# Token-wise mixer projections as pairs of 512-column units, with three edits of order in the same kernel

## The chip, the cores and the metric

The kernel runs on one core of a Trainium2 chip. The metric is the device time of one execution in microseconds, the median of three runs. Engines are called by their names: TensorE (PE, with PEld for its weight loads), VectorE (DVE), ScalarE (ACT), GpSimd (POOL), SyncE (SP, which issues the weight transfers).

## The reference, cut to what matters

Two blocks of two layers each work on 256 tokens of width 1024, in fp32. The first block has a feed-forward part, an attention (in layer 0 a mixer of global and window attention, in layer 1 a neighbourhood attention), an attention to a memory, and another feed-forward part. The second block has a mixer and a convolved feed-forward part per layer. The change touches the mixer of the second block, in both layers, and the order of weight preparation in the first attention:

```python
def _mixer(h, w_in, ...):
    p = h @ w_in
    (qkv, z, beta_r, a_r, hq, hf_fwd, hf_bwd, hi, hgate, gate_dn, gate_hg) = _split(p, IN_SIZES)
    ...
    o_f = _gated_delta_rule(q, k, v, beta[0], g[0])
    ...
    o_dn = _gated_rmsnorm(o_dn, z ..., dn_norm)
    ...
    outs.append((_to_heads(kk, HG_HEADS), _to_heads(logf, HG_HEADS)))
    o_hf = _hgrn2_scan(qh, outs[0][0], ih, outs[0][1])
    ...
    merged = (jax.nn.sigmoid(gate_dn) * (o_dn @ w_branch_dn)
              + jax.nn.sigmoid(gate_hg) * (o_hg @ w_branch_hg))
    return merged @ w_out
```

`hi` and `z` are products of the 256 normed tokens with 1024 x 512 slices of `w_in`. The delta rule needs the inverse of a unit lower triangular matrix per chunk of 64 tokens, head and direction (`triangular_solve`).

## The kernel before, in words

**Weights.** All weights come as one stream of units of 128 x 2048 fp32 (1 MB) through a ring of three slots. SyncE starts the transfer of unit u+3 when unit u has been used (`unit_used`). Each matmul in fp32 accuracy is made of three products of a high and a low part (`THREE`, high x high, high x low, low x high). So each half of a unit, 128 x 1024, is first copied by ScalarE to its high part (`split_half`, line 1492) and then turned by VectorE into its low part (line 2026). `feed(u)` on either engine prepares both halves of unit u+2; ScalarE's first half waits for the transfer and for the first half of unit u (`half_used`), the second half for unit u's end. Both engines have one order of instructions, written out by hand, in which these preparations stand between the other work.

**Matmuls.** `features` (line 804) gives an output with features on the partitions, in matmuls of 256 columns. `tokens` (line 830) gives one with tokens on the partitions: a unit holds 256 columns of the weight over the whole contraction of 1024, in 48 matmuls of 256 columns (line 839), with the token block stationary and the weight moving. It opens both halves of the unit at its start. `to_acc` (line 846) has the same kind of stationary block and 512 columns (line 859). Outputs go to four banks used in turn (`open_tile` waits until the bank's tile of four before has been taken). `keep_busy` (line 785) multiplies constants into a bank or accumulator that nobody reads; each of its products leaves two matmul records.

**The linear mixer** (`mixer2`, TensorE from line 1193, ScalarE from 1786, VectorE from 2605). First come the projections, in the order of `PROJECTED`, with `hi`, `hz` and then `z` as two `tokens` units each; `square_sums` and `decay_sums` stand between `hz` and `z`. ScalarE takes `hi` by a copy and `hz` and `z` with Silu. For z it prepares the unit two further on, takes tile 0, prepares the next, takes tile 1.

Then nine levels k = 0 to 8 follow. At each, VectorE makes arguments two levels ahead (`args`, lines 2574 and 2576), ScalarE an exponential (`level_exp`, line 1821), GpSimd a product with the queries (line 2964), and TensorE the level's score blocks, with the matmuls of the eight gate units between them. VectorE gathers each level's blocks with a mask (line 2589). The near blocks, 16 x 16 parts of the triangular inverse, are set up by `near_start` on VectorE (lines 2688 to 2694: eight masked copies and a subtraction, each waiting for the one before) at k = 2, ahead of the second gate half. From k = 3 on they are solved row by row: `near_row` on TensorE (line 1260) and `near_step` on VectorE (lines 2702 and 2703) wait for one another.

**The doubling** (TensorE from line 1307). From blocks of 16 the inverse grows to 32, 64 and 128. In each of the first two steps, `products` (line 1315, 64 x 64 matmuls) for two groups, then, when ScalarE has copied them, `corrections` (line 1330, 64 x 32 matmuls) for two groups, which VectorE subtracts (line 2752) before the next products. After the last step come state products (line 1180) and the branch matmuls (line 1416).

**The first attention** (`score_max`, `prob_norm`, `take_turned` on VectorE, loop at line 2392; `exps` on ScalarE, line 1580; scores at line 993, transposes at 1008, values at 1021). Groups g of two heads go through scores, maxima, exponentials, norms, transposes and values in turn, with key/value units of the memory (line 839) and output units between. VectorE prepares two weight halves at g = 1 (unit `kv` 4's feed, which splits the first output unit) and two at g = 4.

Of the kernel before, what the change touches and what calls it, by code (L numbers as in the profile page):

```python
# [30 lines left out]
ACT = mybir.ActivationFunctionType  # L31
AX_X = mybir.AxisListType.X

P = 128
# [58 lines left out]
class Plan:  # L93
# [107 lines left out]
    def stages(self):  # L201
# [64 lines left out]
        for l in range(DEPTH):  # L266
            self.from_chip(("rms", 2 * l), 4)
            self.operand(("rms", 2 * l))
            for name, j in PROJECTED:
                self.from_units((name, l, j), 1)  # L270
                if (name, j) == ("hf", 3):
                    self.from_chip(("ba", l), 1)
                if (name, j) == ("hq", 0):
                    self.from_chip(("ba_T", l), 1)
                if (name, j) == ("hz", 1):
                    self.from_chip(("l2", l), 4)
                    self.from_chip(("gcum", l), 1)
# [57 lines left out]


def pack_rows(w):

    n = w.shape[0] // 256
    return w.reshape(n, 2, P, D).transpose(0, 2, 1, 3).reshape(n, P, UW)  # L340
# [19 lines left out]
def weight_stream(a):  # L360
# [32 lines left out]
    for l in range(DEPTH):  # L393
        w = a["w_in_2"][l]


        f, t = pack_features(w[:, 2064:3600]), pack_tokens(w[:, 3600:4624])
        packed = {"hq": f[0:2], "hf": f[2:6], "hi": t[0:2], "hz": t[2:4],
                  "qkv": pack_features(w[:, 0:1536]), "z": pack_tokens(w[:, 1536:2048])}
        out += [packed[name][j:j + 1] for name, j in PROJECTED]  # L400
        out.append(pack_features(w[:, 4624:6672]))
        out.append(pack_branch(a["w_branch_hg_2"][l]))
        out.append(pack_branch(a["w_branch_dn_2"][l]))
        out.append(pack_rows(a["w_out_2"][l]))
        up = a["w_up_2"][l]
        out += pack_ffn(up[:, :FF], up[:, FF:], a["w_down_2"][l])
# [89 lines left out]
def build(nc, weights, x_in, mem_in, consts, cols, ln_g_rows, ln_b_rows, gains, sink, rpb, hmask_in, wba_in, decay_rows, final_norm,  # L496
          out):
    plan = Plan()
    with ExitStack() as ctx:
# [270 lines left out]
        def _(pe):  # L770
# [59 lines left out]
            def tokens(u, t, x_set=None, x2=x2):  # L830
# [13 lines left out]
                j.then_inc(sems["unit_used"], 1)  # L844

            def to_acc(u, src, at, first, last, more=0):

# [345 lines left out]
            def mixer2(l):  # L1193
# [77 lines left out]
                project("hq", 1)  # L1271
                for name in ("hi", "hz"):
                    for j in range(2):
                        project(name, j)
                square_sums()
                decay_sums()
                for j in range(2):
                    project("z", j)

# [59 lines left out]
                for v in range(NEAR, LEVELS - 1):  # L1339
                    for p in range(2):  # L1340
                        for j in (2 * p, 2 * p + 1):

                            pe.wait_ge(*taken(T[("W0", l)] + j if v == NEAR else T[("Z", l, v - 1)] + j))
                        products(v, p)
                    for p in range(2):
                        for j in (2 * p, 2 * p + 1):
                            pe.wait_ge(*taken(T[("Y", l, v)] + j))
                        corrections(v, p)
                pe.wait_ge(sems["hg_out"], l + 1)
                for j in range(2):  # L1350
# [88 lines left out]
        def _(act):  # L1439
# [346 lines left out]
            def mixer2(l):  # L1786
# [87 lines left out]
                for j in range(2):  # L1874
                    feed_one("hi", j)
                    if j == 0:
                        silu_qkv(5)
                    take(T[("hi", l, j)], tok2(hi, j))
                act.wait_ge(sems["qkv_silu"], 6 * l + 4)
# [14 lines left out]
                for j in range(2):  # L1894
                    feed_one("z", j)
                    silu_tokens(T[("z", l, j)], tok2(zs, j))

# [111 lines left out]
        def _(dve):  # L2009
# [382 lines left out]
            for g in range(8 + 2):  # L2392
# [8 lines left out]
                if 1 <= g < 9:  # L2401
                    prob_norm(0, g - 1)
                if g in (1, 4):
                    feed(plan.unit[("kv", 0, 4 + (g - 1) // 3)])
                if g in (6, 9):
# [199 lines left out]
            def mixer2(l):  # L2605
# [100 lines left out]
                for k in range(LEVELS + 2):  # L2706
# [5 lines left out]
                    for g, half in GATE_AT[k]:  # L2712
                        if half == 1 and k == 2:
                            near_start()
# [316 lines left out]
```

## Time and profile before

| | us |
|---|---|
| median of 3 runs | 2211.44 |
| lowest and highest run | 2208.44, 2211.46 |
| profiled execution | 2214.87 |
| its span, first to last instruction | 2212.7 |
| TensorE busy | 2150.1 |
| VectorE busy | 1610.5 |
| ScalarE busy | 1165.7 |

The profile is one execution. Busy times are those in which an engine had an instruction in work; matmuls are pipelined, so that a busy TensorE may still be slower or faster than another busy TensorE. How fast it is shows in the distance from one matmul's start to the next. The mean granted TensorE clock of the execution is 0.992 of full speed.

### The profile page before, as it was taken

The page shows a single profiled execution, that of the slowest core. Times are in us where ns is not written, and L with a number is a line of the kernel's source. Part 1 is how long each engine was busy: PE and PEld are TensorE (multiplying, and loading weights), DVE is VectorE, ACT ScalarE, POOL GpSimd, SP SyncE. Part 2 cuts the span into 40 slices and gives each one's busy share as a digit, 9 for nine tenths or more (in the row PEclk, how much of TensorE's full clock was granted, in tenths as well). Part 3 has the DMA queues.
Part 4 walks back from the last instruction along what each step waited for, and adds up shares of the span by engine and source line. Part 5 has one row for each costly group of instructions (what it writes and reads, how often), then busy time and mean ns, then how long its engine had stood idle before and what let it go on. Part 6 is the DMA issues. An engine that isn't in the chain of part 4 may idle for free.

```text
span 2212.7 us, 36861 instructions
## 1 busy us (share of the span) xinstructions
PE 2150.1 (97%) x14104; PEld 1914.6 (87%) x14104; DVE 1610.5 (73%) x2572; ACT 1165.7 (53%) x1857; POOL 103.8 (5%) x93
## 2 busy tenths in 40 slices
PE   8999999999999999999999999999999999999998
PEld 7888969888888898797888988888888988998887
DVE  6668767766886685577666787777878787767877
ACT  5445455544454455554444477445445477535444
POOL 0000000000400000000000103200000003100000
PEclk9999999999999999999999999999999999989999
DMA  7554514455555544344555343214555443214553
GB/s 279 190 190 157 188 58 172 140 205 201 211 207 190 190 174 170 115 172 149 190 189 190 138 153 115 96 51 160 190 190 190 153 153 115 77 58 169 191 189 145
DMA packets 51848, 357.19 MB, mean 161 GB/s; under 512 B 6032, under 2 KB 6672, under 8 KB 10256
## 3 DMA queue, kind: packets, MB, share of 16 engines
q1 hardware_dynamic: 47360, 342.54, 43.2%
q0 software_dynamic: 3088, 10.71, 1.5%
q10 hardware_dynamic: 1280, 2.24, 0.3%
q8 instruction: 87, 1.43, 0.2%
q14 instruction: 33, 0.27, 0.0%
HBM read 354.42 MB, written 1.05 MB: 161 GB/s over the span
## 4 chain that ended last, share of the span: by engine, by line
PE 79%; DVE 9%; ACT 7%; DMA 3%; issue 2%; SPq 0%; DVEq 0%; ACTq 0%
PE tile L825 21%; PE acc L859 20%; PE tile L827 11%; PE tile L813 10%; PE tile L839 6%; DMA ring<-weights 3%; DVE ring_lo L2026 2%; ACT w_hi L1492 2%; PE tile L1416 2%; PE tile L1180 2%; PE tile L1021 1%; PE tile L993 1%; PE tile L1330 1%; PE tile L1008 1%; DVE work L2692 1%
## 5 line engine op out<-in xcount | busy, mean ns | idle before, releaser
L2026 DVE TENSOR_TENSOR ring_lo<-ring,w_hi 128x1024 fp32r<-128x1024 f32 x648 | 785.7, 1233 | 431.8 <-ACT w_hi L1492 428.8
L1492 ACT ACTIVATE w_hi<-ring 128x1024 fp32r<-128x1024 f32 x648 | 657.3, 1054 | 705.0 <-DMA ring<-weights 531.5
L825 PE MATMUL tile<-xT_parts,w_hi 128*128 128x512 f32 x2112 | 529.3, 392 | 3.5 <-DVE ring_lo L2026 2.3
L825 PEld LDWEIGHTS tile<-xT_parts,w_hi 128*128 128x128 f32 x2112 | 382.5, 189 | 78.0 <-DVE ring_lo L2026 2.5
L813 PE MATMUL tile<-xT_parts,w_hi 128*128 128x256 f32 x1792 | 328.1, 285 | 5.4 <-DVE ring_lo L2026 2.9
L827 PEld LDWEIGHTS tile<-xT_parts,ring_lo 128*128 128x128 f32 x2112 | 288.1, 190 | 20.6
L827 PE MATMUL tile<-xT_parts,ring_lo 128*128 128x256 f32 x2112 | 294.5, 282 | 0.0
L813 PEld LDWEIGHTS tile<-xT_parts,w_hi 128*128 128x128 f32 x1792 | 279.1, 192 | 10.4 <-issue 5.4
L813 PE MATMUL tile<-xT_parts,ring_lo 128*128 128x256 f32 x896 | 253.4, 283 | 0.0
L859 PE MATMUL acc<-w_hi,hidden_hi 128*128 128x512 f32 x528 | 206.5, 391 | 2.0 <-DVE hidden_lo L2068 2.0
L859 PE MATMUL acc<-w_hi,hidden_lo 128*128 128x512 f32 x528 | 206.2, 391 | 0.0
L859 PE MATMUL acc<-ring_lo,hidden_hi 128*128 128x512 f32 x528 | 205.4, 389 | 0.0
L813 PEld LDWEIGHTS tile<-xT_parts,ring_lo 128*128 128x128 f32 x896 | 171.7, 192 | 0.0
L839 PE MATMUL tile<-w_hi,xT_parts 128*128 128x256 f32 x704 | 127.7, 284 | 7.3 <-ACT work L1781 3.2
L859 PE MATMUL acc<-w_hi,xT_parts 128*128 128x512 f32 x384 | 121.0, 396 | 1.1 <-DVE xT_parts L2017 1.1
L859 PEld LDWEIGHTS acc<-w_hi,hidden_hi 128*128 128x128 f32 x528 | 99.4, 188 | 21.9 <-DVE hidden_lo L2068 2.8
L859 PEld LDWEIGHTS acc<-ring_lo,hidden_hi 128*128 128x128 f32 x528 | 99.1, 188 | 21.1
L839 PEld LDWEIGHTS tile<-w_hi,xT_parts 128*128 128x128 f32 x704 | 109.7, 192 | 8.5 <-issue 5.0
L859 PEld LDWEIGHTS acc<-w_hi,hidden_lo 128*128 128x128 f32 x528 | 99.4, 188 | 18.2
L1452 ACT ACTIVATE work<-tile 128x512 f32<-128x512 f32 (+3 forms) x163 | 88.4, 561 | 38.5 <-PE tile L1180 14.6
L839 PE MATMUL tile<-ring_lo,xT_parts 128*128 128x256 f32 x352 | 99.6, 283 | 0.0
L859 PEld LDWEIGHTS acc<-w_hi,xT_parts 128*128 128x128 f32 x384 | 71.7, 188 | 17.8 <-issue 1.7
(296 smaller groups left out, 2804.3 us busy)
## 6 DMA issues: line engine op xcount, KB each, us to landing
ring<-weights SPq DMA_DIRECT2D x324, 1024.0 KB, 4.8
work<-ln_g_rows POOLq DMA_DIRECT2D x8, 512.0 KB, 5.9
work<-ln_b_rows POOLq DMA_DIRECT2D x8, 512.0 KB, 6.9
work<-rpb POOLq DMA_DIRECT2D x8, 219.0 KB, 6.0
x<-x_in SPq DMA_DIRECT2D x1, 1024.0 KB, 5.8
work<-mem_in ACTq DMA_DIRECT2D x1, 1024.0 KB, 6.8
out<-x SPq DMA_DIRECT2D x2, 512.0 KB, 2.6
const<-consts SPq DMA_DIRECT2D x1, 672.0 KB, 14.5
```

What stands on the lines that cost most here:

```text
L813: j = mm(ps[:, f * S:(f + 1) * S], w[a][:, k, :], x2[b][:, k, :], start=(k == 0 and i == 0), stop=(k == KT - 1 and i == 2))
L825: mm(ps[:, :], high[:, k, :], xT_parts[:, :, k, :], start=(k == 0), stop=False)
L827: j = mm(ps[:, 0:S], low[:, k, :], xT_hi[:, k, :], start=False, stop=(k == KT - 1))
L839: j = mm(ps[:, tt * 256:(tt + 1) * 256], x2[b][:, k, tt * P:(tt + 1) * P], w[k // 4][a][:, k % 4, :], start=(k == 0 and i == 0), stop=(k = ...
L859: j = mm(acc[b][:, :], src[d][:, at + k, (b // 2) * P:(b // 2 + 1) * P], w[k][c][:, 0, (b % 2) * 512:(b % 2 + 1) * 512], start=(first and ...
L993: i = mm(ps[:, tt * S:(tt + 1) * S], qs[m][:, tt * P:(tt + 1) * P], ks[m], start=(m == 0), stop=(m == len(qs) - 1))
L1008: i = nc.tensor.transpose(ps[:, st * S + tt * P:st * S + (tt + 1) * P], prob[:, e % 6, tt, st * P:(st + 1) * P], ident)
L1180: i = mm(part(ps[:, h * P:(h + 1) * P]), lhsT(h), rhs(h), start=True, stop=True)
L1416: i = mm(ps[:, f * S:(f + 1) * S], w[c][:, k, f * P:(f + 1) * P], x2[d][:, 2 * q0 + k, :], start=(k + p == 0), stop=(k == 3 and p == 2))
L1452: A(dst, ps[:, :] if src is None else src(ps), ACT.Copy, scale=scale).then_inc(tile_taken[t % NB], 1)
L1492: A(high_of(u, h), half_of(ring, u, h), ACT.Copy).then_inc(sems["w_hi"], 1)
L2026: V.tensor_tensor(half_of(ring_lo, u, h), half_of(ring, u, h), high_of(u, h).bitcast(F32), ALU.subtract).then_inc(sems["w_lo"], 1)
```

## The change

`hi` and `z` are each packed as two units that hold all 512 columns over half of the contraction (`pack_wide`). `tokens_wide` opens both output tiles, one for each block of 128 tokens, and runs 24 matmuls of 512 columns per unit; it opens one half of a unit at a time and reports it used when it is through. Both tiles are ready only at the end of the second unit, so ScalarE prepares both following units before it takes the two tiles. In the doubling, `keep_busy` is called ahead of the wait for the first correction and behind each group of corrections, with two products each. In the first attention, VectorE's two halves at g = 1 move to the ends of g = 2 and g = 3, one each. At k = 2, `near_start` moves on VectorE from ahead of the second gate half to ahead of the first: before `args` of level 4 and before a weight half.

```diff
--- before.py
+++ after.py
@@ -268,6 +268,9 @@
             self.operand(("rms", 2 * l))
             for name, j in PROJECTED:
                 self.from_units((name, l, j), 1)
+                if j == 1 and name in ("hi", "z"):
+                    for t in range(2):
+                        self.ready[self.tile[(name, l, t)]] = ("unit_used", self.units)
                 if (name, j) == ("hf", 3):
                     self.from_chip(("ba", l), 1)
                 if (name, j) == ("hq", 0):
@@ -334,6 +337,11 @@
     return w.reshape(KT, P, c, 256).transpose(2, 1, 0, 3).reshape(c, P, UW)
 
 
+def pack_wide(w):
+
+    return w.reshape(2, 4, P, 512).transpose(0, 2, 1, 3).reshape(2, P, 2048)
+
+
 def pack_rows(w):
 
     n = w.shape[0] // 256
@@ -395,8 +403,8 @@
 
 
         f, t = pack_features(w[:, 2064:3600]), pack_tokens(w[:, 3600:4624])
-        packed = {"hq": f[0:2], "hf": f[2:6], "hi": t[0:2], "hz": t[2:4],
-                  "qkv": pack_features(w[:, 0:1536]), "z": pack_tokens(w[:, 1536:2048])}
+        packed = {"hq": f[0:2], "hf": f[2:6], "hi": pack_wide(w[:, 3600:4112]), "hz": t[2:4],
+                  "qkv": pack_features(w[:, 0:1536]), "z": pack_wide(w[:, 1536:2048])}
         out += [packed[name][j:j + 1] for name, j in PROJECTED]
         out.append(pack_features(w[:, 4624:6672]))
         out.append(pack_branch(a["w_branch_hg_2"][l]))
@@ -843,6 +851,19 @@
                             j.then_inc(sems["half_used"], 1)
                 j.then_inc(sems["unit_used"], 1)
 
+            def tokens_wide(u, t):
+
+                ps = [open_tile(t + tt) for tt in range(TT)]
+                for j in range(2):
+                    for h in range(2):
+                        w = open_half(u + j, h, 2)
+                        for k in range(2):
+                            for tt in range(TT):
+                                for i, (c, d) in enumerate(THREE):
+                                    m = mm(ps[tt][:, :], x2[d][:, 4 * j + 2 * h + k, tt * P:(tt + 1) * P], w[c][:, k, :],
+                                           start=(j + h + k + i == 0), stop=(j + h + k == 3 and i == 2))
+                        m.then_inc(sems["unit_used" if h else "half_used"], 1)
+
             def to_acc(u, src, at, first, last, more=0):
 
 
@@ -1269,13 +1290,12 @@
                 small_turned(l)
                 project("qkv", 5)
                 project("hq", 1)
-                for name in ("hi", "hz"):
-                    for j in range(2):
-                        project(name, j)
+                tokens_wide(U[("hi", l, 0)], T[("hi", l, 0)])
+                for j in range(2):
+                    project("hz", j)
                 square_sums()
                 decay_sums()
-                for j in range(2):
-                    project("z", j)
+                tokens_wide(U[("z", l, 0)], T[("z", l, 0)])
 
                 pe.wait_ge(sems["spread"], NEAR_STEPS)
                 rows = iter(range(1, NEAR_STEPS + 1))
@@ -1344,8 +1364,11 @@
                         products(v, p)
                     for p in range(2):
                         for j in (2 * p, 2 * p + 1):
+                            if j == 0:
+                                keep_busy(acc[3][:, 0:S], 2)
                             pe.wait_ge(*taken(T[("Y", l, v)] + j))
                         corrections(v, p)
+                        keep_busy(acc[3][:, 0:S], 2)
                 pe.wait_ge(sems["hg_out"], l + 1)
                 for j in range(2):
                     turn4(T[("hg_T", l)] + j, lambda b: hz[:, b % 2, hd(2 * j + b // 2)])
@@ -1875,7 +1898,8 @@
                     feed_one("hi", j)
                     if j == 0:
                         silu_qkv(5)
-                    take(T[("hi", l, j)], tok2(hi, j))
+                for j in range(2):
+                    take(T[("hi", l, j)], hi[:, j, :])
                 act.wait_ge(sems["qkv_silu"], 6 * l + 4)
                 for j in range(4):
                     A(pair(l2s, j), pair(qkvT, j), ACT.Square).then_inc(sems["l2_sq"], 1)
@@ -1893,7 +1917,8 @@
                     A(pair(l2s, j), pair(l2s, j), ACT.Exp, scale=-0.5).then_inc(sems["l2_inv"], 1)
                 for j in range(2):
                     feed_one("z", j)
-                    silu_tokens(T[("z", l, j)], tok2(zs, j))
+                for j in range(2):
+                    take_func(T[("z", l, j)], zs[:, j, :], ACT.Silu)
 
                 def prepare(k):
                     if k == 0:
@@ -2400,8 +2425,10 @@
                     take_turned(0, g - 2, 1)
                 if 1 <= g < 9:
                     prob_norm(0, g - 1)
-                if g in (1, 4):
-                    feed(plan.unit[("kv", 0, 4 + (g - 1) // 3)])
+                if g in (2, 3):
+                    feed(plan.unit[("kv", 0, 4)], halves=(g - 2,))
+                if g == 4:
+                    feed(plan.unit[("kv", 0, 5)])
                 if g in (6, 9):
                     feed(plan.unit[("out", 0, (g - 6) // 3)])
             split_out(0, 2)
@@ -2710,7 +2737,7 @@
                         near_step(next(rows))
                     prepare(k)
                     for g, half in GATE_AT[k]:
-                        if half == 1 and k == 2:
+                        if half == 0 and k == 2:
                             near_start()
                         if (g, half) in NEAR_AFTER_HALF:
                             near_step(next(rows))
```

## Rows read from the trace of the kernel before

**Rows 1.** Page, part 1: busy time, share of the span, instructions of each engine.
```profile
PE 2150.1 (97%) x14104; PEld 1914.6 (87%) x14104; DVE 1610.5 (73%) x2572; ACT 1165.7 (53%) x1857; POOL 103.8 (5%) x93
```

**Rows 2.** Windows: stretch, its us, engines' busy us (instructions), granted clock, DMA.
```profile
280.52:287.35 6.83, 6.83 (x25) 4.36 (x23) 3.68 (x11) 3.41 (x12) 0.00 (x0) 0.51 0.00 0
1435.12:1469.34 34.22, 30.41 (x574) 28.92 (x573) 24.99 (x65) 17.54 (x27) 0.00 (x0) 1.00 0.01 3
1923.92:1965.21 41.29, 40.28 (x573) 38.89 (x573) 24.98 (x65) 17.87 (x27) 0.00 (x0) 0.71 0.01 2
1929.16:1953.05 23.89, 23.70 (x325) 22.86 (x323) 14.96 (x41) 11.20 (x13) 0.00 (x0) 0.50 0.01 2
```

**Rows 3.** Windows of lines 839 (256 columns) and 859 (512) alone.
```profile
1304.06:1327.16 23.10, 23.10 (x192) 23.05 (x192) 1.00 0.49 179
...
1547.90:1553.37 5.47, 5.47 (x24) 4.33 (x24) 1.00 0.54 192
```

**Rows 4.** Timeline: start, us, engine line op, tiles, count [idle before <-releaser]; first gate.
```profile
1349.59 0.47 PE L813 MATMUL tile<-xT_parts,w_hi 128*128 128x256 f32 x2 [0.27 <-ACT work L1452]
```

**Rows 5.** Timeline of ACT around z, layer 0.
```profile
1339.32 1.28 ACT L1794 ACT_TABLE_LOAD   x1
1340.62 0.60 ACT L1794 ACTIVATE work<-tile 128x512 f32<-128x512 f32 x1
1343.25 2.01 ACT L1492 ACTIVATE w_hi<-ring 128x1024 fp32r<-128x1024 f32 x2 [2.04 <-DMA ring<-weights]
...
1345.76 1.28 ACT L1821 ACT_TABLE_LOAD   x1
1347.05 1.91 ACT L1821 ACTIVATE work<-work 128x2048 f32<-128x2048 f32 x1
```

**Rows 6.** Timeline of DVE at levels 2 and 3, layer 0.
```profile
1374.03 1.22 DVE L2574 TENSOR_TENSOR work<-work 128x1024 f32<-128x1024 f32 x1 [0.17 <-DVE work L2675]
...
1377.44 5.89 DVE L2692 COPY_PREDICATED work<-hmask,work 128x256 f32<-128x256 uint8 x8
...
1386.20 1.22 DVE L2574 TENSOR_TENSOR work<-work 128x1024 f32<-128x1024 f32 x1
```

**Rows 7.** Timeline of PE, near rows of levels 3 and 4, layer 0.
```profile
1383.61 0.41 PE L1260 MATMUL acc<-work,spread_own 128*128 128x32 f32 x2 [1.85 <-DVE work L2694]
...
1390.12 0.43 PE L1260 MATMUL acc<-work,spread_own 128*128 128x64 f32 x2 [1.13 <-DVE work L2703]
```

**Rows 8.** Timeline of POOL, layer 0.
```profile
1380.13 2.42 POOL L2964 TENSOR_TENSOR work<-work 128x1024 f32<-128x1024 f32 x1 [6.92 <-ACT work L1821]
```

**Rows 9.** Line 2692, both layers: count, ns min/median/max, first and last start, form.
```profile
L2692 DVE COPY_PREDICATED work<-hmask,work x16: 440/456/2482, 1377.4 to 1871.7; 128x256 f32<-128x256 uint8 x16
```

**Rows 10.** Windows of line 788 alone: 21 constant products in a row.
```profile
1213.02:1222.24 9.22, 9.22 (x42) 7.78 (x41) 1.00 0.33 114
```

**Rows 11.** Timeline of PE in the doubling, layer 0.
```profile
1437.70 3.92 PE L1330 MATMUL tile<-work 64*64 64x32 f32 x128 [0.50 <-ACT work L1955]
...
1443.31 1.15 PE L1315 MATMUL tile<-work 64*64 64x64 f32 x32 [0.72 <-DVE work L2752]
```

**Rows 12.** Timeline of DVE in the first attention.
```profile
275.89 2.36 DVE L2026 TENSOR_TENSOR ring_lo<-ring,w_hi 128x1024 fp32r<-128x1024 f32 x2
278.16 1.28 DVE L2254 TENSOR_REDUCE nmx<-tile 128x2 f32<-128x512 f32 x2
...
281.40 0.69 DVE L2254 TENSOR_REDUCE nmx<-tile 128x2 f32<-128x512 f32 x1
```

**Rows 13.** Timeline of ACT in the first attention.
```profile
278.88 0.47 ACT L1580 ACTIVATE work<-tile,nmx 128x256 f32<-128x256 f32 x1 [2.98 <-DVE nmx L2254]
```

**Rows 14.** Timeline of PE in the first attention.
```profile
279.95 2.98 PE L993 MATMUL tile<-work 64*128 64x256 f32 x8 [2.24 <-ACT work L1580]
...
285.72 1.94 PE L1021 MATMUL tile<-work 128*64 128x256 f32 x8
...
290.00 0.36 PE L839 MATMUL tile<-w_hi,mem_hi 128*128 128x256 f32 x1
```

## The prediction

> **What bounds the kernel now.** I read the page's busy times first: TensorE is busy 97% of the span, so an edit pays where it shortens TensorE's own work or an idle stretch of TensorE [rows 1]. Next, the granted clock by stretch: it is 1.00 almost everywhere, but two stretches show the lower of the two levels, 1.2 GHz: 6.8 us in the first attention, and 23.9 us in the doubling of the second linear layer [rows 2]. The two linear layers run the same instructions, so the same stretch is timed at both levels: from the first product to the first branch matmul it takes 34.2 us in layer 0 at clock 1.00 and 41.3 us in layer 1 at mean clock 0.71 [rows 2]. The lower clock costs 7.1 us there. Then I went to each edited place, to see on which engine TensorE's next wait ends.
>
> **Part 1: the wide projections.** What matters is the step from one matmul to the next, not one instruction's modelled length. 192 matmuls of 256 columns take 23.10 us, 120.3 ns each; 24 of 512 columns, with the same kind of stationary block, take 5.47 us, 227.9 ns each [rows 3]. One wide matmul replaces two narrow ones and saves 2 x 120.3 - 227.9 = 12.7 ns. "hi" and "z" have 48 such pairs each, in two layers: 192 x 12.7 ns = 2.4 us, 0.61 us for each projection.
>
> Does it reach the end? For "hi" the next chains (square sums, ScalarE's logarithm, decay sums) hang on TensorE, so z starts 0.61 us earlier. Behind z it is otherwise. TensorE starts the first gate only when ScalarE has taken level 0's tile [rows 4], and ScalarE takes it after the first level's exponential. ScalarE's order before: halves of gate 0, table load for Silu, Silu of z0, halves of gate 1 (which waited for the weight transfer), Silu of z1, table load, exponential [rows 5]. After, both units are split first, then come load, both Silus, load, exponential: the first load (1.28 us) and the first Silu (0.60) stood in the wait for the transfer, and now stand behind it. The transfer itself follows the end of z0, whose ring slot it fills; it comes earlier by 0.61 + 0.30 = 0.91 us. From gate 1's split to the exponential it was 1347.05 - 1343.25 = 3.80 us [rows 5]; it becomes 3.80 + 1.28 + 0.60 - 0.1 of overlap = 5.58. So the exponential, and with it the first gate, starts 5.58 - 3.80 - 0.91 = 0.87 us later than before. ScalarE has no idle time in the next 20 us to give it back. The saving of part 1 is eaten: 0.9 us lost in each layer. Bounds: 1.2 gained (ScalarE is no bound after all) and 1.3 lost (the transfer does not come earlier at all) in each layer.
>
> The rows show the exponential starting within 0.02 us of the end of its load [rows 5]. The Trainium skill ("ScalarE: Activation LUTs", What ACT_TABLE_LOAD costs) puts a switch of tables at 1.28 us and another 1.38 us of drain. The trace agrees with the first and shows no second; by the page, the sum below would be 2 x 1.38 = 2.8 us worse.
>
> **Part 2: the near blocks first.** At k = 2 VectorE ran arguments (1374.03, two of 1.22 us), a weight half, then the near blocks [rows 6]; TensorE's first near row waited 1.85 us for them [rows 7]. The eight copies take 5.89 us [rows 6]. GpSimd's product ran from 1380.13 for 2.42 us in the middle of them [rows 8], and one copy of the eight lasted 2.48 us where the median is 0.46 [rows 9]. Moved up, the near blocks run while GpSimd is idle: 2.0 us less. They end near 1378.2. The level-4 arguments end 4.1 us later than before, near 1380.6; ScalarE's exponential (1.91 [rows 5]) and GpSimd's product follow, 1382.5 to 1384.9, in time for TensorE's level 4, after which the third near row waited until 1390.12 [rows 7]. But VectorE, 2.0 us ahead, reaches the next arguments (1386.20 before [rows 6]) near 1384.2, while GpSimd works; they wait to 1384.9 and lose some 0.9 us with restart. The second near step, which ends that wait of 1.13 us [rows 7], comes 2.0 - 0.9 = 1.1 us earlier. No DMA is issued in what moves; the weight half that is moved back feeds a gate one level later. Bounds: 0 and 2.0 gained in each layer.
>
> That VectorE and GpSimd exclude each other is what the Trainium skill says ("SBUF — State Buffer", Who interferes with whom): a VectorE instruction with two SBUF inputs and a reading GpSimd instruction block one another whole, and the order of issue decides who waits. That rule speaks against the edit's full worth: the block moves, it does not vanish. Without it the gain would be 2.0.
>
> Parts 1 and 2 lie in one chain: 0.9 - 1.1 = 0.2 us gained per layer, 0.4 in all.
>
> **Part 3: the constants in the doubling.** For each of two steps, two constant products ahead of the first correction and two behind each group: 12 per layer. 21 of them, back to back, took 9.22 us (42 records): 0.44 us each [rows 10]; 5.3 us per layer. They cover waits of 0.50 and 0.72 us [rows 11] and, an estimate, some 0.2 us at the next step: 1.4 us. Behind each, VectorE's subtractions and ScalarE's copies start later by what has been added, and the sigmoid that TensorE later waits for hangs on the last of them. So 3.9 us per layer come on the path at full clock. They go to a free accumulator and to no queue. In layer 0 that is a loss of 3.9. In layer 1 the dense products stand where only small matmuls and gaps stood before the fall; I take it that the clock holds: 34.2 + 3.9 = 38.1 against 41.3, 3.2 gained. Together 0.7 lost. Bounds per layer: 2.5 and 5.3 for the constants.
>
> **Part 4: the attention's weight halves.** At g = 1 VectorE splits a unit for 2.36 us before the maxima of g = 2 (278.16) [rows 12]; ScalarE's exponentials wait 2.98 us for the maxima [rows 13], and TensorE 2.24 us, from 277.71, for the tile [rows 14]. The clock falls 0.57 us after that wait ends, and for 6.8 us [rows 2]. With the split moved on, the maxima start at 275.89 and TensorE finds its tile. From the maxima of g = 2 to those of g = 3 it was 281.40 - 278.16 = 3.24 us [rows 12]; a half split of 1.2 us comes between, so the latter start at 275.89 + 3.24 + 1.2 = 280.3. One reduction (0.69) and two exponentials (0.47 each) later, near 282.1, TensorE starts the values, 285.72 before [rows 14], after a new wait of some 1.6 us (its work from 277.71 ends near 280.5). From the values to the next key unit it was 290.00 - 285.72 = 4.28 us, 1.63 of them at half clock [rows 2, 14]; 3.6 at full clock give 285.7: 4.3 us gained, 2.2 of them the wait and the rest the clock. Bounds: 1.5 and 4.5. The split unit belongs to an output projection two units later.
>
> **Sum.** The profiled execution took 2214.87 us (2212.7 span and 2.2 around it): 2214.9 - 0.4 + 0.7 - 4.3 = 2210.9. It stands 3.4 us above the median (2211.44), and the three runs differ by 3.0. In this trace the stretches at low clock make some 9 us, so I put part of that distance down to runs that lose less clock, which the change can't give back, and carry over half of it, 1.7 us: forecast 2209.2 us, 0.1% below the median. What a measurement of this kernel can tell from no change is about 0.2%, 4.4 us.
>
> **Rivals.** (a) *ScalarE does not eat part 1*: the transfer comes earlier, or the Silu load does. For it: the 2 us of waiting before gate 1's split [rows 5]. Then the first gate comes 1.2 us earlier in each layer instead of 0.9 later, 4.2 in all: 2205.0.
> (b) *The clock falls in the attention all the same*, at the new wait of 1.6 us. Only the old wait goes: 2.2 instead of 4.3, so 2211.3.
> (c) *The slower side: the timed runs keep their clock in layer 1's doubling already.* Layer 0 did, with the same instructions [rows 2]. Then the constants cost 3.9 us twice with nothing back. With 2.2 from the attention and 0.4 from parts 1 and 2 that is 7.8 - 2.6 = 5.2 slower than the median: 2216.6. It decides if the median run before shows no fall there; against it stands the trace.
> (d) *The constants do not hold the clock*, so part 3 does not do its work: at half clock 12 of them cost 10.5 us in layer 1, some 9 on the path, instead of a gain of 3.2: 2221.
>
> **Chances.** Forecast 0.45; (a) 0.2; (b) 0.15; (c) 0.13; (d) 0.07. The forecast's own range, from the bounds of parts 1 to 4, is 2205.5 to 2213. The range that takes in (a) and (b) and the edge of (c) is 2204 to 2215. Faster by over 0.2% (below 2207.0): most of (a) and a quarter of the forecast, 0.32. Slower by over 0.2% (above 2215.9): (d) and over half of (c), 0.14. Within: 0.54.
>
> **What would show it.** Part 1: 48 matmuls of 512 columns at 228 ns for each projection, and a first gate that waits for ScalarE some 2 us instead of 0.27. Part 2: no wait before the first near row, copies that take 3.9 us, a slow argument subtraction beside GpSimd, and a wait before the second and third near row. Part 3: clock 1.00 in both doublings and about 38 us for each stretch of [rows 2]. Part 4: no wait of 2.24 us, and clock 1.00 around 280 us. A first gate that starts earlier than before, a layer-0 stretch below 36 us, or a clock that falls in either doubling would prove me wrong.

## The result and the profile after

The changed kernel takes 2216.91 us (median of 8 runs, 2213.79 to 2218.45); eight runs of the kernel before had a median of 2209.25 us (2208.14 to 2213.09). The ratio is 1.0030, with a 95% interval of 1.0021 to 1.0039: 6.6 us slower, between 4.6 and 8.6 (the two medians lie 7.7 apart). The forecast was 2209.2 with a range of 2204 to 2215; the time lies above the range, and within 0.3 us of the 2216.6 that rival (c), the slower side, gave.

Yet the profiled executions stand almost level: 2215.36 us after (span 2213.2), 2214.87 before. That is the first clue. The profiled execution of before lies above all eight of its timed runs; that of after lies amid its own.

The profile after, by stretch: the windows view with the columns of [rows 2], for the first attention, the two doublings (first product to first branch matmul), 3.5 us behind the start of layer 1's first gate, and 3.4 us near the start of the kernel.

```profile
277.00:292.00 15.00, 14.16 (x96) 11.55 (x95) 13.15 (x40) 8.49 (x33) 0.00 (x0) 1.00 0.09 37
1432.88:1472.12 39.24, 36.60 (x598) 33.06 (x597) 24.98 (x65) 17.54 (x27) 0.00 (x0) 1.00 0.01 2
1926.47:1965.71 39.24, 36.61 (x598) 33.07 (x597) 24.99 (x65) 17.53 (x27) 0.00 (x0) 1.00 0.01 3
...
1842.90:1846.40 3.50, 3.50 (x19) 3.50 (x18) 0.00 (x0) 3.38 (x12) 2.75 (x2) 0.51 0.02 5
...
13.39:16.80 3.41, 3.41 (x13) 2.93 (x12) 3.26 (x4) 1.91 (x2) 0.00 (x0) 0.50 0.99 410
```

The attention and both doublings run at clock 1.00 now. A doubling takes 39.24 us in either layer, where it took 34.22 at full clock and 41.29 with the fall [rows 2]: 5.0 us more in layer 0, 2.1 less in layer 1.

TensorE's timeline after, at the places of [rows 4], [rows 7] and [rows 14], and the constants in the doubling (columns as in [rows 4]):

```profile
283.90 1.09 PE L1042 MATMUL tile<-work 128*64 128x256 f32 x8 [0.84 <-ACT work L1603]
...
1344.40 2.05 PE L1201 MATMUL tile<-const,small 128*128 128x128 f32 x16
1348.69 0.47 PE L821 MATMUL tile<-xT_parts,w_hi 128*128 128x256 f32 x2 [2.24 <-ACT work L1475]
...
1380.71 0.30 PE L1281 MATMUL acc<-work,spread_own 128*128 128x32 f32 x2
...
1387.86 0.43 PE L1281 MATMUL acc<-work,spread_own 128*128 128x64 f32 x2 [1.65 <-DVE work L2730]
...
1434.89 1.13 PE L796 MATMUL acc<-const 128*128 128x256 f32 x4
1435.95 2.06 PE L1350 MATMUL tile<-work 64*64 64x32 f32 x64
1437.93 1.13 PE L796 MATMUL acc<-const 128*128 128x256 f32 x4
1438.99 2.06 PE L1350 MATMUL tile<-work 64*64 64x32 f32 x64
```

The wait of 2.24 us for the attention's exponentials [rows 14] has become one of 0.84 us ahead of the values. The first gate waits 2.24 us for ScalarE where it waited 0.27 [rows 4]. The wait of 1.85 us at the first near row [rows 7] is gone, and the third near row waits 1.65 where it waited 1.13. In the doubling TensorE waits nowhere between products and corrections: a pair of constants stands there, and from its start to the next matmul pass 1.06 us.

Set against each other place by place, with starts of the same instruction in both profiles: the changed kernel lags by 1.8 us ahead of the attention (it spent 3.4 us at half clock in its first 17 us, a part that the change does not touch), leads by 2.3 behind it, by 1.9 just ahead of layer 0's hi, by 0.9 at its first gate, by 2.3 at its third near row, and lags by 2.8 behind its doubling. In layer 1 the lag is 2.8 just ahead of hi, 3.8 at the first gate, 2.5 at the third near row and 0.5 behind the doubling. So part 4 gave 4.1 us, parts 1 and 2 together some 0.3 in each layer, and part 3 cost 5.0 in layer 0 and gave 2.1 in layer 1. Every size but that of part 3 is near the forecast's. What the two profiles can't show is which clock the timed runs before had in layer 1's doubling, and that is what the experiments ask first.

### The profile page after: what moved, and what is told of

It is laid out like the page before. It is cut to its first block, busy times and chain, and to the rows that moved or that the text cites. A ratio compares the mean times of both kernels' runs of the same rounds, so it can differ in the third digit from the quotient of the medians.

```text
span 2213.2 us, 36569 instructions
## 1 busy us (share of the span) xinstructions
PE 2151.5 (97%) x13960; PEld 1905.5 (86%) x13960; DVE 1607.7 (73%) x2572; ACT 1165.1 (53%) x1857; POOL 103.3 (5%) x93
## 3 DMA queue, kind: packets, MB, share of 16 engines
q10 hardware_dynamic: 1280, 2.24, 0.3%
## 4 chain that ended last, share of the span: by engine, by line
PE 78%; DVE 9%; ACT 7%; DMA 4%; issue 2%; SPq 0%; DVEq 0%; ACTq 0%
PE tile L833 21%; PE acc L880 20%; PE tile L835 11%; PE tile L821 10%; PE tile L847 5%; DMA ring<-weights 3%; DVE ring_lo L2051 3%; ACT w_hi L1515 2%; PE tile L1439 2%; PE tile L863 2%; PE tile L1201 1%; PE tile L1042 1%; PE tile L1014 1%; PE acc L796 1%; PE tile L1350 1%
## 5 line engine op out<-in xcount | busy, mean ns | idle before, releaser
L847 PE MATMUL tile<-w_hi,xT_parts 128*128 128x256 f32 x448 | 81.2, 284 | 4.1 <-DVE nmx L2290 2.9
L880 PE MATMUL acc<-ring_lo,xT_parts 128*128 128x512 f32 x192 | 74.8, 390 | 0.0
L1538 ACT ACTIVATE hidden<-work 128x256 f32<-128x256 f32 x44 | 18.4, 418 | 106.7 <-DVE work L2534 106.7
```

Source lines behind the costliest of these rows:

```text
L847: j = mm(ps[:, tt * 256:(tt + 1) * 256], x2[b][:, k, tt * P:(tt + 1) * P], w[k // 4][a][:, k % 4, :], start=(k == 0 and i == 0), stop=(k = ...
L880: j = mm(acc[b][:, :], src[d][:, at + k, (b // 2) * P:(b // 2 + 1) * P], w[k][c][:, 0, (b % 2) * 512:(b % 2 + 1) * 512], start=(first and ...
```

## Experiments

Ratios are to runs of the kernel before on the same chip and in the same batch (median 2209.9 us of 27 runs in the first batch, 2210.5 of 33 in the second, 2210.9 of 17 in the third), with 95% intervals. A ratio times that median gives the microseconds.

**The kernel before, unchanged.** No edit.

> The kernel before, unchanged, timed against itself and profiled a second time. Theory A (most executions of before keep their clock in layer 1's doubling, and the profiled one was an exception): ratio 1.000; the second profile shows the stretch of 34.2 us in both layers at clock 1.00 and a span some 7 us shorter than 2212.7, and the mean clock of most timed runs is 0.995 or more. Theory B (the fall to half clock there is the rule, as in the first profile): ratio 1.000 too, but the second profile shows some 41 us at a mean clock near 0.71 in layer 1, and the mean clock of most runs is near 0.992.

Ratio 1.0005 (0.9994 to 1.0016). The second profile, windows view of the attention and the two doublings:

```profile
270.00:300.00 30.00, 27.76 (x184) 21.62 (x184) 20.28 (x58) 17.28 (x51) 0.00 (x0) 0.94 0.20 71
...
1435.12:1469.88 34.76, 30.40 (x574) 28.91 (x573) 24.99 (x65) 17.54 (x27) 0.00 (x0) 1.00 0.01 3
1924.51:1958.74 34.23, 30.42 (x574) 28.85 (x573) 24.98 (x65) 17.54 (x27) 0.00 (x0) 1.00 0.01 2
```

The attention loses some of its clock again (0.94 over 30 us). Layer 1's doubling holds it and takes 34.23 us; the span is 2206.3 against 2212.7. The runs of the three batches list a mean clock each: of 88 timed runs of the kernel before, this one's among them, 76 are at 0.995 or above and 5 at 0.992 or below, as the profiled one was. Those 5 take 2215.0 to 2218.4 us. Theory A holds: the fall in [rows 2] is an exception, by this count some 1 run in 18, and the profile had caught one. A mean clock does not say where a fall stood, but even all runs at 0.994 or below are only 12 of the 88. (The eight runs of before beside the changed kernel list no clock; that they kept it, too, is inferred.)

**The constants alone**, on the kernel before:

```diff
                         for j in (2 * p, 2 * p + 1):
+                            if j == 0:
+                                keep_busy(acc[3][:, 0:S], 2)
                             pe.wait_ge(*taken(T[("Y", l, v)] + j))
                         corrections(v, p)
+                        keep_busy(acc[3][:, 0:S], 2)
```

> The kernel before with only the constant products of part 3. In the profile after, layer 0's doubling stretch rose from 34.2 to 39.2 us. Theory A: both layers pay 5.0 us and nothing comes back: 10.0 us slower, about 2219. Theory B: layer 1 goes from 41.3 to 39.2 us, so 5.0 - 2.1 = 2.9 us slower, about 2212. By the forecast's sum it was 0.7 us slower.

Ratio 1.0051 (1.0037 to 1.0064, five runs): 11.3 us slower, between 8.2 and 14.1. Theory A's 10.0 lies in the interval, theory B's 2.9 and the forecast's 0.7 do not. Both doublings take the same 39.24 us as in the changed kernel:

```profile
1438.45:1477.69 39.24, 36.61 (x598) 33.06 (x597) 24.98 (x65) 17.55 (x27) 0.00 (x0) 1.00 0.01 2
1932.28:1971.52 39.24, 36.60 (x598) 33.06 (x597) 24.99 (x65) 17.55 (x27) 0.00 (x0) 1.00 0.01 3
```

**The changed kernel without the constants**: the diff above, taken out again.

> The changed kernel without the constant products (parts 1, 2 and 4 stay). Theory A: 10.0 us less than the changed kernel, 2207; against before that is 0.6 from parts 1 and 2 and 2.2 to 4.3 from part 4, so 2204.5 to 2207, faster than before. Theory B: 2.9 us less than the changed kernel, 2214, still slower than before.

Median 2203.73, ratio 0.9979 (0.9970 to 0.9988): 4.6 us faster than before, and 13.2 less than the changed kernel's median in another batch. By the two ratios, 1.0030 and 0.9979, the constants make 0.0051 of the time, as they did alone. The sign of the whole change hangs on part 3.

**The attention's halves alone**, on the kernel before:

```diff
-                if g in (1, 4):
-                    feed(plan.unit[("kv", 0, 4 + (g - 1) // 3)])
+                if g in (2, 3):
+                    feed(plan.unit[("kv", 0, 4)], halves=(g - 2,))
+                if g == 4:
+                    feed(plan.unit[("kv", 0, 5)])
```

> The kernel before with only part 4 (the split of the attention's weight halves moved on). Theory A: the wait of 2.24 us goes, with or without a fall of the clock before: 2.2 us faster where runs of before keep their clock here, 4.3 where it falls, so 2205 to 2207. Theory B, which needs another cost for the 7.7 us: nothing gained or slower, 2209 or more, with a new wait in the attention.

Ratio 0.9984 (0.9975 to 0.9993): 3.5 us faster. Its profile happens to hold the other layer's fall: here layer 0's doubling loses the clock and layer 1's keeps it.

```profile
1433.76:1475.06 41.30, 40.28 (x574) 38.86 (x573) 24.98 (x65) 17.88 (x27) 0.00 (x0) 0.71 0.01 2
1930.06:1964.26 34.20, 30.41 (x574) 28.80 (x573) 24.98 (x65) 17.66 (x27) 0.00 (x0) 1.00 0.01 3
```

So it is not layer 1 that does it. Nine of the profiles are of kernels without any of the constants: of their 18 doublings 3 took 41.3 us, 2 took 36.3, and 13 took 34.2 to 34.9. The three long falls stand in three of nine profiled executions, more often than the 5 in 88 timed runs would suggest; why is not shown.

**The wide projections alone**: the changed kernel without parts 2, 3 and 4 (the edits of the other experiments, undone).

> The kernel before with only part 1 (hi and z wide). The forecast's step: TensorE saves 1.2 us per layer, ScalarE's Silu pair behind the transfer loses it, and the first gate starts 0.9 us later (1.0 in the profile after); 1.7 to 2 us slower, about 2211.5, with an idle stretch of TensorE of some 2.2 us ahead of the first gate in each layer. Rival (a): ScalarE is no bound, 2.4 us faster, about 2207.5.

Ratio 1.0009 (1.0000 to 1.0019): 2.0 us slower, between 0 and 4.2. TensorE's timeline at the first gate:

```profile
1348.05 0.35 PE L821 MATMUL tile<-xT_parts,w_hi 128*128 128x256 f32 x1 [2.23 <-ACT work L1472]
```

Rival (a), 2.4 us faster, is out: part 1 by itself does not pay here.

**The near blocks first, alone**, on the kernel before:

```diff
-                        if half == 1 and k == 2:
+                        if half == 0 and k == 2:
                             near_start()
```

> The kernel before with only part 2 (near blocks ahead of the arguments). The forecast's step: 2.0 us gained at the first near row and 0.9 given back by the next arguments beside GpSimd, 1.1 per layer, 2.2 in all; the profile after showed 1.3 per layer, 2.7 in all: 2207 to 2208. If nothing is given back, 4 us, 2206; if the arguments that move back hold up the gates, nothing gained.

Ratio 0.9996 (0.9983 to 1.0010): 0.9 us faster, anything from 3.8 faster to 2.2 slower. Three of its twelve runs had a mean clock of 0.990 or 0.991 and took over 2215 us, which widens the interval; the total decides nothing. The trace shows what was expected, no wait at the first near row and 1.65 us at the third:

```profile
1384.42 0.30 PE L1260 MATMUL acc<-work,spread_own 128*128 128x32 f32 x2
...
1391.58 0.32 PE L1260 MATMUL acc<-work,spread_own 128*128 128x64 f32 x1 [1.65 <-DVE work L2703]
```

**The Silu table loaded early**, on the changed kernel without constants:

```diff
-                for j in range(2):
-                    feed_one("z", j)
+                feed_one("z", 0)
+                nc.scalar.preload_act_table_set("silu_and_others")
+                feed_one("z", 1)
```

> The changed kernel without the constants, and with ScalarE's table for Silu loaded ahead of gate 1's halves, in its wait for the transfer. If ScalarE's chain between the transfer and the exponential holds up the first gate: the 1.28 us of the load leave it in each layer, the idle stretch of TensorE ahead of the first gate falls from 2.2 to about 1.0 us, 2.6 us less than without constants, some 2201. If VectorE or the near rows are the bound behind it, the stretch falls but the end stays within 1 us of 2203.7.

ScalarE's timeline, and then TensorE's at the first gate:

```profile
1338.82 1.28 ACT L1916 ACT_TABLE_LOAD   x1
1342.76 2.00 ACT L1512 ACTIVATE w_hi<-ring 128x1024 fp32r<-128x1024 f32 x2 [2.66 <-DMA ring<-weights]
1344.67 1.07 ACT L1801 ACTIVATE work<-tile 128x512 f32<-128x512 f32 x2
1345.75 1.28 ACT L1841 ACT_TABLE_LOAD   x1
1347.05 1.91 ACT L1841 ACTIVATE work<-work 128x2048 f32<-128x2048 f32 x1
...
1349.59 0.36 PE L821 MATMUL tile<-xT_parts,w_hi 128*128 128x256 f32 x1 [1.09 <-ACT work L1472]
```

The load stands in the wait for the transfer, and the first gate's wait falls from 2.24 to 1.09 us: the chain on ScalarE is what the gate waits for. Ratio 0.9971 (0.9960 to 0.9981), 6.4 us faster than before; the gain over the kernel without constants (0.9979) is inside both intervals, so by the runs the expected 2.6 us can't be told from nothing. The median of 2203.98 is what the other case named, within 1 us of 2203.7.

**z narrow again**, hi wide, no constants: `z` packed with `pack_tokens`, projected with `project("z", j)` and taken with `silu_tokens` behind each half, as before.

> The changed kernel without the constants, and with z as narrow units again (hi stays wide). If ScalarE's order behind z loses what the wide form saves: TensorE gives back 0.6 us per layer, and the first gate's idle stretch falls from 2.2 to 0.3 us: 1.3 us less per layer, 2.7 in all against the kernel without constants, some 2201. If ScalarE is no bound, 1.2 us more than it: 2205.

```profile
1344.21 0.36 PE L821 MATMUL tile<-xT_parts,w_hi 128*128 128x256 f32 x1 [0.22 <-ACT work L1473]
```

The first gate's wait is back at 0.22 us. Ratio 0.9974 (0.9962 to 0.9987), 5.7 us faster than before; again not told apart from 0.9979. The median of 2204.37 is nearer the other case's 2205 than 2201.

**Only the constants ahead of the first corrections**: of the diff above the `if j == 0` lines alone, 4 of 12 per layer.

> The kernel before with only the constants ahead of the first corrections (two in each of the two steps, 4 of the 12). If a pair costs the 1.06 us by which a group steps in the profile after, and covers only the wait that stood at its own place: 1.06 - 0.50 at the first step and 0.5 to 1.06 at the second, so a stretch of 35.3 to 35.8 us where it was 34.2, at full clock. If the forecast's 0.44 us for one and 0.50 of cover held: 34.2 + 0.38 + 0.88 at most, so 35.0 to 35.5.

```profile
1434.87:1470.68 35.81, 33.85 (x582) 31.85 (x581) 24.99 (x65) 17.55 (x27) 0.00 (x0) 0.95 0.01 3
1925.65:1961.42 35.77, 32.46 (x582) 30.19 (x581) 24.98 (x65) 17.55 (x27) 0.00 (x0) 1.00 0.01 3
```

At full clock (layer 1) 35.77 us, 1.6 more than 34.2: two pairs of 1.06 less the one wait of 0.50. The forecast's 35.5 at most is missed. This kernel has a single execution, of 2211.11 us, so only its trace is read.

**The constants doubled**: `keep_busy(acc[3][:, 0:S], 4)` at both places of the changed kernel.

> The changed kernel with twice the constants: four at each of the six places of a layer instead of two. If one costs 0.53 us wherever it stands and nothing is left to cover, the stretch grows from 39.2 by 12 x 0.53 = 6.4 to 45.6 us; if one in a longer run costs the forecast's 0.44 us, by 5.3 to 44.5 us, and the loss of the first two of each group is in their start; if waits are still being covered, by less than 5.

The windows of both doublings, then one group of constants and the corrections behind it on TensorE's timeline:

```profile
1432.48:1476.90 44.42, 43.13 (x622) 39.00 (x621) 24.98 (x65) 17.54 (x27) 0.00 (x0) 0.96 0.01 2
1931.31:1975.73 44.42, 41.78 (x622) 37.63 (x621) 24.99 (x65) 17.54 (x27) 0.00 (x0) 1.00 0.01 3
```

```profile
1434.49 1.99 PE L796 MATMUL acc<-const 128*128 128x256 f32 x8
1436.41 2.06 PE L1350 MATMUL tile<-work 64*64 64x32 f32 x64
```

The stretch grows by 5.2 us to 44.42, as the middle case said. A group of four steps in 1.92 us, a pair in 1.06: two more cost 0.86, 0.43 each, and a group has 0.20 us of its own. The single execution took 2225.31 us.

**The second near step early**, on the kernel with z narrow:

```diff
-                        if (g, half) in NEAR_AFTER_HALF:
+                        if (g, half) in NEAR_AFTER_HALF and (g, half) != (3, 1):
                             near_step(next(rows))
                         if half == 0 and k < LEVELS - 1:
                             args(l, k + 2)
+                        if (g, half) == (3, 0):
+                            near_step(next(rows))
```

> The changed kernel without the constants, with z narrow, and with VectorE's second near step ahead of the weight half that stood before it. If that half (1.2 us) is what the third near row waits for, TensorE's idle stretch of 1.65 us there falls to 0.5 and the end comes 2.4 us earlier in all than with z narrow alone (0.9974 of before): about 0.9963 of before, 2201 to 2202. If GpSimd's block on the arguments sets it, or the half is needed at once, nothing is gained: 0.9974.

```profile
1384.21 0.43 PE L1281 MATMUL acc<-work,spread_own 128*128 128x64 f32 x2 [0.52 <-DVE work L2727]
1384.48 2.00 PE L1201 MATMUL tile<-work 128*128 128x128 f32 x16
1387.21 0.48 PE L821 MATMUL tile<-xT_parts,w_hi 128*128 128x256 f32 x2 [0.73 <-DVE work L2613]
```

The third near row's wait falls to 0.52 as expected, and a new wait of 0.73 us stands behind it, for the selection (line 2613) that VectorE runs behind the moved-back halves. Of 1.13 us gained 0.73 are given back. Ratio 0.9973 (0.9962 to 0.9985): no difference to z narrow (0.9974).

**The same stretch in every profile.** The totals can't tell these orders apart, but the traces can, up to the doubling. From the start of the square sums (512 columns, line 1227 before) to the doubling's first product (line 1315 before), TensorE's timelines give, in us:

| profile | layer 0 | layer 1 |
|---|---|---|
| before | 108.0 | 107.8 |
| before, second profile | 108.1 | 108.0 |
| wide projections alone | 109.7 | 109.6 |
| near blocks alone | 106.8 | 106.6 |
| without constants (parts 1, 2, 4) | 108.2 | 108.4 |
| the same, Silu table early | 107.0 | 107.0 |
| the same, z narrow | 106.6 | 106.6 |
| z narrow, second near step early | 106.4 | 106.4 |

Profiles with the same order in this stretch differ by up to 0.3 us. So, by the means of the rows, part 1 loses some 1.7 us here in each layer, from which its saving ahead of the square sums, 0.65, comes off; part 2 gains 1.3. Over the kernel without constants, the early table gains 1.3 and z narrow 1.7. What ScalarE held up at the first gate does reach the doubling. How much of that reaches the end, the timed runs do not resolve.

## Why the prediction was wrong

**The step that failed is part 3 in layer 1:** "In layer 1 the dense products stand where only small matmuls and gaps stood before the fall; I take it that the clock holds", 3.2 gained. The clock does hold, but in the timed runs there was nothing to win: 5 of 88 show the mean clock that goes with such a fall. The stretch of 41.3 us, from which the 3.2 were counted, is 34.2 to 34.9 in 13 doublings of 18, so layer 1 pays for the constants as layer 0 does. The forecast's 0.7 us for part 3 was 10.0 by the traces and 11.3 by the runs. The sum took one execution's exception for the rule. What spoke against it stood in the text: layer 0 with the same instructions was at 1.00, the execution was 3.4 us above the median, and rival (c) drew the conclusion. The sum took off only "half of it, 1.7 us", and kept as a gain the 3.2 that a run without the fall can't give. The signs named for part 3 came true (clock 1.00, about 38 us for each stretch); they ask about the profile after, and none asks about the timed runs before, which rival (c) had named as what decides.

Rival (c) had the mechanism, and its 0.13 was too little. That it hit the time within 0.3 us is in part luck: it priced the change at 5.2 us, with 3.9 per layer where 5.0 were measured, and counted from a median of 2211.44 where the eight runs beside the changed kernel had 2209.25.

**Part 3's size was off as well.** Forecast 5.3 us less 1.4 of cover, 3.9 per layer; measured 39.24 - 34.20 = 5.0. The unit of 0.44 us from a row of 21 [rows 10] is right for one more constant (0.43), but six groups per layer each pay 0.20 us on top: 12 x 0.43 + 6 x 0.20 = 6.4. That is the term that was too small. The 1.4 us of cover was about right. TensorE's timeline behind the last corrections of layer 0, before and after:

```profile
1449.53 2.05 PE L1360 MATMUL tile<-work 64*64 64x64 f32 x32 [0.17 <-DVE work L2752]
1451.79 0.27 PE L1367 MATMUL tile<-work 64*64 64x64 f32 x1 [0.21 <-ACT work L1452]
```

```profile
1452.08 2.07 PE L1383 MATMUL tile<-work 64*64 64x64 f32 x32
1454.58 0.27 PE L1390 MATMUL tile<-work 64*64 64x64 f32 x1 [0.42 <-ACT work L1475]
```

The waits of 0.50 and 0.72 [rows 11] and of 0.17 us are gone, 1.4 in all, and the next is 0.2 longer: 6.4 - 1.4 + 0.2 = 5.2, near the 5.0 measured. Of the twelve, only those beside a wait cover anything.

**Part 1 went as forecast.** The saving on TensorE is there: from just ahead of hi to the start of the square sums the changed kernel gains 0.65 us (forecast 0.61). ScalarE's timeline after:

```profile
1340.43 2.01 ACT L1515 ACTIVATE w_hi<-ring 128x1024 fp32r<-128x1024 f32 x2 [3.89 <-DMA ring<-weights]
1342.46 1.28 ACT L1804 ACT_TABLE_LOAD   x1
1343.75 1.08 ACT L1804 ACTIVATE work<-tile 128x512 f32<-128x512 f32 x2
1344.85 1.28 ACT L1844 ACT_TABLE_LOAD   x1
1346.15 1.91 ACT L1844 ACTIVATE work<-work 128x2048 f32<-128x2048 f32 x1
```

From gate 1's split to the exponential it is 5.72 us (forecast 5.58, before 3.80 [rows 5]); the first gate starts 1.0 us later in each layer, counted from just ahead of hi (forecast 0.9), behind a wait of 2.24 (forecast some 2). Both loads are followed by the next instruction within 0.02 us of their end, so the 1.38 us of drain that the Trainium skill ("ScalarE: Activation LUTs", What ACT_TABLE_LOAD costs) adds shows in no row here.

**Part 2 went as forecast in the traces.** VectorE's timeline after, and GpSimd's product:

```profile
1373.19 3.85 DVE L2719 COPY_PREDICATED work<-hmask,work 128x256 f32<-128x256 uint8 x8 [0.24 <-DVE work L2702]
...
1383.34 1.83 DVE L2601 TENSOR_TENSOR work<-work 128x1024 f32<-128x1024 f32 x1
1385.09 1.21 DVE L2603 TENSOR_TENSOR work<-work 128x1024 f32<-128x1024 f32 x1
1386.23 1.21 DVE L2051 TENSOR_TENSOR ring_lo<-ring,w_hi 128x1024 fp32r<-128x1024 f32 x1
```

```profile
1381.57 2.52 POOL L2991 TENSOR_TENSOR work<-work 128x1024 f32<-128x1024 f32 x1 [9.26 <-ACT work L1844]
```

The copies take 3.85 us (forecast 3.9; 5.89 before [rows 6]). The next arguments start inside GpSimd's product, which ends at 1384.09, and one takes 1.83 us instead of 1.22. From the first gate to the third near row each layer gains 1.3 us (forecast 1.1); in the timed runs alone the gain is not told from nothing. The Trainium skill ("SBUF — State Buffer", Who interferes with whom) describes such a block; the rows agree with it: it moved from the copies to the arguments.

**Part 4 went as forecast in the trace**: 4.1 us (forecast 4.3), clock 1.00, a new wait of 0.84 us where 1.6 was named. From the values to the next key unit it took 287.68 - 283.90 = 3.8 us at full clock, where the prediction put 3.6 (by its own rows 4.28 - 1.63 / 2 = 3.5). Alone the part gave 3.5 us in the timed runs (1.5 to 5.5). The fall that it removes, unlike that of the doubling, is the rule: five of six profiles with the old order show half clock between 280 and 289 us, none of seven with the new.

**The account.** By the runs of each part alone: 11.3 us for the constants, 2.0 for part 1, -0.9 for part 2 and -3.5 for part 4, 8.9 in all. By the traces: 10.0, 2 x 1.0, 2 x -1.3, and -2.2 (the wait alone) to -4.1 for part 4, 5.3 to 7.2 in all. Measured are 6.6 by the ratio (4.6 to 8.6) and 7.7 by the medians. Both sums fit that within the intervals of the parts, which are some microseconds wide; that one of them comes near is no further proof. Five of the kernels here beat both: part 4 alone (0.9984), the kernel without constants, and that with the Silu table early, with z narrow, or with the second near step early too (0.9971 to 0.9979); which is best, these runs don't say.

## What to carry to other kernels

Before a stall is priced from one profile, find out whether it is in most executions: compare the profiled time with every timed run, and the same code elsewhere in the trace; a profile that lies above all its runs shows something that the median does not pay for. Work that is added to keep an engine busy costs time in every run, wherever it stands beside no wait; here each group of it had a start of its own, so price the group and not the instruction. A unit that becomes ready later moves what its reader did in a free gap; look there before counting the producer's saving.

## What the runs showed that was not expected

The granted clock differs between executions of the same instructions. Of the 18 doublings without constants three fell for 23.9 us (twice in layer 1, once in layer 0) and 13 took no more than 34.9 us. All six with the full constants or twice as many took 39.24 or 44.42 us, and in one of them the clock still fell for 3.4 us (layer 0 with the constants doubled, mean clock 0.96 over the stretch above). So few, with falls so rare, do not show that the constants prevent them. What sets off a fall, and why one lasts 3.4 us and another 23.9, stays open.

Waits of one length had different sequels: of eight first-gate waits of 2.24 us in four profiles with wide z (both layers), three were followed by half clock within 0.7 us of their end, and five were not. And a fall need not cost. That of 1842.9 in the changed kernel made it lose 1.5 us within the first gate; the lag was back at its old 3.8 us at the next gate (1853.04, 1849.19 before), ahead of which the kernel before had waited twice, 0.44 and 0.54 us. In five of the 13 short doublings the clock fell for 3.4 us too; layer 0 without the constants took its 34.20 us all the same:

```profile
1429.51:1463.71 34.20, 31.91 (x574) 30.38 (x573) 24.98 (x65) 17.66 (x27) 0.00 (x0) 0.95 0.01 3
```
